# Scoring and searching half of the expert-key lists one stage earlier

### What does this kernel compute?

```python
def peer_ffn(x, wq, keys, u_tab, v_tab):   # 8 heads, 128 keys per side, top 16, x is (512, 1024)
    q = jnp.einsum('td,dn->tn', xt, wq).reshape(T, 8, 2, 128)
    s1 = jnp.einsum('thd,hkd->thk', q[:, :, 0], keys[0])
    s2 = jnp.einsum('thd,hkd->thk', q[:, :, 1], keys[1])
    v1, i1 = lax.top_k(s1, 16)
    v2, i2 = lax.top_k(s2, 16)
    cand = (v1[..., :, None] + v2[..., None, :]).reshape(T, 8, 256)
    top_s, pos = lax.top_k(cand, 16)
    gate = jax.nn.softmax(top_s, axis=-1)
    ...   # y[t] = sum over the chosen experts e of gate * gelu(u_e . x_t) * v_e
```

### What was edited?

Lists 0 to 7 are scored inside the query stage, between the products of its second pass, into banks 4 to 7; ScalarE copies the scores to space in the `far_rows` ring, which is free at that time. VectorE searches four of these lists for all four token tiles and the other four for tile 0 there (five of eight searches), and the remaining three at the start of the routing. The keys are loaded before the last block of query weights. The routing scores and searches only lists 8 to 15, its scores, exponentials and transposes have new places between the chunks, and the transposes of the last tile come before the last four chunks rather than after them.

```diff
@@ query_stage
                         load(2)
+                        sp.wait_ge(s["x_out"], 16 * DT)
+                        sp.dma_start(keys[:], a["peer_keys"][layer]).then_inc(lists.keys_in, 16)
                         load(3)
-                        sp.wait_ge(s["x_out"], 16 * DT)
                         load_next(sp)
...
+                        def early_scores(block):
+                            if block == 0:
+                                pe.wait_ge(lists.keys_in, 16)
+                                for parity in range(2):
+                                    pe.wait_ge(kept[parity], 4)
+                            for t in range(NT):
+                                if block:
+                                    pe.wait_ge(lists.kept, t + 1)
+                                for q in range(4):
+                                    mm = nc.tensor.matmul(bank[4 + t][:, q * P:(q + 1) * P], qT[:, block, q, t * P:(t + 1) * P],
+                                                          keys[:, 4 * block + q, :], start=True, stop=True)
+                                mm.then_inc(lists.scored, 1)
                         for n in range(8):
                             b, cols = n // 4, slice(n % 4 * P, (n % 4 + 1) * P)
+                            if n in (2, 3):
+                                early_scores(n - 2)
+                            if n >= 4:
+                                pe.wait_ge(lists.kept, NT + n - 3)
                             pe.wait_ge(kept[n % 2], n // 2 + 1)
...
+                        def keep_scores(block):
+                            for t in range(NT):
+                                act.wait_ge(lists.scored, NT * block + t + 1)
+                                copy(lists.scores[:, block, t].rearrange("p q n -> p (q n)"), bank[4 + t][:]).then_inc(lists.kept, 1)
+                        act.wait_ge(s["x_out"], 16 * DT)
+                        keep_scores(0)
+                        keep_scores(1)
                         for b in range(2):
                             keep(act, copy, 1, b, 0)
...
-                        for b in range(2):
-                            keep(dve, copy, 1, b, 1)
+                        for t in range(NT):
+                            lists.search(dve, link, 0, t)
+                        keep(dve, copy, 1, 0, 1)
+                        lists.search(dve, link, 1, 0)
+                        keep(dve, copy, 1, 1, 1)
@@ EarlyLists (new)
+    def search(self, dve, link, block, t):
+        V = self.nc.vector
+        dve.wait_ge(self.kept, NT * block + t + 1)
+        sc = self.scores[:, block, t]
+        at = slice(4 * block, 4 * block + 4)
+        best, ix = self.best[:, t, at], self.best_ix[:, t, at]
+        for n in range(4):
+            ins = V.max(best[:, n, 0:8], sc[:, n, :])
+        link(ins)
+        for n in range(4):
+            V.max_index(ix[:, n, 0:8], best[:, n, 0:8], sc[:, n, :])
+            ins = V.match_replace(sc[:, n, :], best[:, n, 0:8], sc[:, n, :], LOWEST)
+        link(ins)
+        for n in range(4):
+            ins = V.max(best[:, n, 8:16], sc[:, n, :])
+        link(ins)
+        for n in range(4):
+            ins = V.max_index(ix[:, n, 8:16], best[:, n, 8:16], sc[:, n, :])
+        link(ins)
@@ route_stage
+        CHUNKS = EC * AHEAD_ROUTE
+        SCORE_AT = {6: 1, 16: 2, 26: 3}
+        EXP_AT = {11: 0, 21: 1, 31: 2, 41: 3}
+        TURN_AT = {24: 1, 34: 2, 44: 3}
+        GATHER_AT = 18
...
-                pe.wait_ge(keys_in, 16)
                 score(0)
                 for c in range(LEAD):
                     ahead.multiply(pe, 0, c)
-                for t in range(NT - 1):
-                    chunks(ahead.multiply, pe, t, 0, 2)
-                    score(t + 1)
-                    chunks(ahead.multiply, pe, t, 2, TURN_AT)
-                    if t > 1:
-                        turn(t - 1, 4 * t + 12)
-                    chunks(ahead.multiply, pe, t, TURN_AT, PER_TILE)
-                chunks(ahead.multiply, pe, NT - 1, 0, TURN_AT)
-                turn(NT - 2, 4 * NT + 4)
-                chunks(ahead.multiply, pe, NT - 1, TURN_AT, PER_TILE)
+                for chunk in range(LEAD, CHUNKS):
+                    if chunk in SCORE_AT:
+                        score(SCORE_AT[chunk])
+                    if chunk in TURN_AT:
+                        turn(TURN_AT[chunk])
+                    ahead.multiply(pe, chunk // EC, chunk % EC)
                 ahead.multiply_for_next(pe, 0)
-                turn(NT - 1, 4 * NT + 4)
...
@@ vector, route_stage
+                for t in range(1, NT):
+                    early.search(dve, link, 1, t)
+                V.tensor_copy(bests[:, :, 0:FIRST, :], early.best)
+                link(V.tensor_copy(bests_ix[:, :, 0:FIRST, :], early.best_ix))
                 for t in range(NT):
-                    dve.wait_ge(sc_ready, 4 * t + 8)
+                    dve.wait_ge(sc_ready, BANKS * t + 2 * BANKS)
...   # the same search as before, over the 8 later lists in place of 16
```

More of the change, by code:

```diff
@@ L636, in _, with query_stage @@
                             peer_before.clear(pool)
-        def query_stage(layer, merged, early, keys, mixed, qT, load_next, raw, wo_in):
+        def query_stage(layer, merged, early, keys, mixed, qT, lists, load_next, raw, wo_in):
             with ExitStack() as ctx:
@@ L913, in load_next @@
                         def load_next(sp):
-                            sp.dma_start(keys[:], a["peer_keys"][layer]).then_inc(peer("rt_keys_in"), 16)
                             for r in range(2):
                                 load_u(sp, r)
-                        query_stage(layer, merged, far.rows, keys, mixed, qT, load_next, w_raw, wo_in)
+                        early_lists = EarlyLists(nc, far.rows, peer)
+                        query_stage(layer, merged, far.rows, keys, mixed, qT, early_lists, load_next, w_raw, wo_in)
                         projecting.close()
@@ L922, in build_program @@
                         u = (ur, uh, ul)
-                        route_stage(nc, a, layer, sb, peer, bank, qT, keys, (xh, xl), u, first_u("sp", NG_FULL + AHEAD_ROUTE),
-                                    ident, iota_row, rowT, listed, gateT, gate_part, far)
+                        route_stage(nc, a, layer, sb, peer, bank, qT, keys, early_lists, (xh, xl), u,
+                                    first_u("sp", NG_FULL + AHEAD_ROUTE), ident, iota_row, rowT, listed, gateT, gate_part, far)
                     storing = spread_stage(nc, a, layer, sb, peer, bank, (xh, xl), u, first_u("ex", 0), first_u("ex", 1), iota_row, rowT,
@@ L1357, in add, with __init__, route_stage @@
                                             in1=self.x[:], op0=ALU.mult, op1=ALU.add).then_inc(self.used, 1)
-def route_stage(nc, a, layer, sb, sem, bank, qT, keys, x, u, load_next, ident, iota_row, rowT, listed, gateT, gate_part,
+class EarlyLists:
+    BLOCKS = 2
+    LISTS = 4 * BLOCKS
+    def __init__(self, nc, rows, sem):
+        self.nc = nc
+        self.scores = rows[:, 0:4, :].rearrange("p (b t) (h n) -> p b (t h) n", b=self.BLOCKS, n=P).rearrange(
+            "p b (t q) n -> p b t q n", q=4)
+        self.best = rows[:, 4, 0:512].rearrange("p (t l k) -> p t l k", t=NT, k=TOPK)
+        self.best_ix = rows[:, 4, 512:1024].bitcast(U32).rearrange("p (t l k) -> p t l k", t=NT, k=TOPK)
+        self.keys_in = sem("rt_keys_in")
+        self.scored = sem("rt_early_scored")
+        self.kept = sem("rt_early_kept")
+    def search(self, dve, link, block, t):
[17 more added lines that the diff above has]
+        link(ins)
+def route_stage(nc, a, layer, sb, sem, bank, qT, keys, early, x, u, load_next, ident, iota_row, rowT, listed, gateT, gate_part,
                 far):
@@ L1367, in route_stage @@
     with ExitStack() as ctx:
[L1368 to L1371, removed]
+        FIRST = early.LISTS
+        LATER = N_LISTS - FIRST
+        BANKS = LATER // 4
+        sc = sb(ctx, "sc", [P, LATER, P])
+        sc2 = sb(ctx, "sc2", [P, LATER, P])
+        bests = sb(ctx, "best", [P, NT, N_LISTS, K])
+        bests_ix = sb(ctx, "best_ix", [P, NT, N_LISTS, K], U32)
         lists = sb(ctx, "lists", [P, 2, K, H])
@@ L1383, in route_stage @@
         total = sb(ctx, "total", [P, H])
-        keys_in = sem("rt_keys_in")
         scored = sem("rt_scored")
@@ L1417, in _ @@
                 pool.sem_inc(ahead.u_low, 4)
-                for chunk in range(EC * AHEAD_ROUTE):
-                    ahead.low(pool, chunk // EC, chunk % EC)
-                    if chunk == PER_TILE + 2:
+                for chunk in range(CHUNKS):
+                    if chunk == GATHER_AT:
                         for m in range(RING):
                             far.gather(pool, m)
+                    ahead.low(pool, chunk // EC, chunk % EC)
                 ahead.low_for_next(pool, 0)
@@ L1427, in score @@
                 def score(t):
-                    for j in range(4):
```

(53 more changed lines are left out.)

### What does the profiler show before the change?

The page is one execution under the profiler, slowest core; times in us unless marked ns, Lnnn a source line. Parts: engine busy times, 40 slices in busy tenths (PEclk is TensorE's granted clock), DMA queues, the critical chain, the costliest instruction groups (busy, mean ns, idle before and its releaser), DMA issues. The chain is left out here.

```text
span 3742.6 us, 53812 instructions
## 1 busy us (share of the span) xinstructions
PE 3677.8 (98%) x20266; PEld 3263.2 (87%) x20266; DVE 2776.2 (74%) x4663; ACT 1489.8 (40%) x2178; POOL 1022.2 (27%) x654
## 2 busy tenths in 40 slices
PE   9999999999999999999999999999999999999999
PEld 7878888999999999888888787889999999998887
DVE  5256635499988888898762665365999798888997
ACT  2254522344663333333322545233447643333332
POOL 1000000264005555554100000002640065555541
PEclk9999999999999999999999999999999999999999
DMA  4312524354789999999732225243537899999996
GB/s 159 117 63 70 172 84 141 113 185 159 217 259 372 365 360 337 361 414 388 299 130 95 75 67 172 76 146 115 204 144 232 274 368 364 359 344 358 406 389 240
DMA packets 323829, 860.20 MB, mean 230 GB/s; under 512 B 21056, under 2 KB 119360, under 8 KB 298432
## 3 DMA queue, kind: packets, MB, share of 16 engines
q1 hardware_dynamic: 249920, 589.39, 44.2%
q0 software_dynamic: 73728, 268.47, 18.8%
HBM read 763.41 MB, written 94.37 MB: 229 GB/s over the span
## 5 line engine op out<-in xcount | busy, mean ns | idle before, releaser
L97 PE MATMUL bank<-xT_low,u_high 128*128 128x384 f32 (+1 forms) x2144 | 731.6, 341 | 16.0 <-DVEq L2112 9.5
L99 PE MATMUL bank<-xT_high,u_low 128*128 128x384 f32 (+1 forms) x2144 | 725.3, 338 | 0.0
L98 PE MATMUL bank<-xT_high,u_high 128*128 128x384 f32 (+1 forms) x2144 | 725.2, 338 | 0.0
L97 PE MATMUL bank<-v_low,w_high 128*128 128x512 f32 x1536 | 598.2, 389 | 0.5 <-DVE v_low L2139 0.4
L99 PE MATMUL bank<-v_high,w_low 128*128 128x512 f32 x1536 | 598.1, 389 | 0.0
L98 PE MATMUL bank<-v_high,w_high 128*128 128x512 f32 x1536 | 598.0, 389 | 0.0
L1332 POOL DMA_INDIRECT far_rows<-peer_u_rows_dram,far_index x256 | 375.4, 1466 | 687.2 <-DVE far_dots L1338 633.8
L1264 POOL TENSOR_TENSOR u_low<-merged,u_high 128x1024 fp32r<-128x1024 f32 x96 | 244.1, 2556 | 1089.8 <-ACT u_high L1259 1089.8
L1332 POOL DMA_INDIRECT far_rows<-peer_v_dram,far_index x256 | 384.3, 1501 | 340.1 <-DVE x_far L1356 291.7
L2051 ACT ACTIVATE v_high<-v_raw 128x1024 fp32r<-128x1024 f32 x256 | 257.2, 1052 | 457.3 <-PE bank L99 411.0
L97 PEld LDWEIGHTS bank<-xT_low,u_high 128*128 128x128 f32 x2144 | 405.5, 189 | 22.9 <-DVEq L2112 10.1
(11 more groups left out here) (453 smaller groups left out, 6776.0 us busy)
## 6 DMA issues: line engine op xcount, KB each, us to landing
merged<-peer_u_dram SPq DMA_DIRECT2D x128, 1024.0 KB, 7.6
v_raw<-peer_v_dram SPq DMA_DIRECT2D x128, 1024.0 KB, 8.9
gates_scratch<-stage SPq DMA_DIRECT2D x24, 2048.0 KB, 8.7
G<-gates_scratch SPq DMA_DIRECT2D x64, 768.0 KB, 8.0
hidden_scratch<-ahead_hid SPq DMA_DIRECT2D x72, 384.0 KB, 2.8
hid<-hidden_scratch SPq DMA_DIRECT2D x36, 768.0 KB, 8.2
mg_raw<-w_merge_dram SPq DMA_DIRECT2D x28, 768.0 KB, 4.2
merged<-w_in_dram SPq DMA_DIRECT2D x20, 1024.0 KB, 6.1
```

The lines of the kernel that those rows point to most:

```text
L97: nc.tensor.matmul(out, lh, rl, start=first, stop=False)
L98: nc.tensor.matmul(out, lh, rh, start=False, stop=False)
L99: return nc.tensor.matmul(out, ll, rh, start=False, stop=last)
```

### How long did it take before?

| | |
|---|---|
| median of 3 runs | 3747.39 us |
| profiled execution, its own time | 3744.28 us |
| its span | 3742.6 us |
| TensorE products busy | 3677.8 us (98%) |
| TensorE weight loads busy | 3263.2 us (87%) |
| VectorE busy | 2776.2 us (74%) |
| ScalarE busy | 1489.8 us (40%) |
| GpSimd busy | 1022.2 us (27%) |
| mean granted clock of TensorE | 0.996 |

### What was predicted before the run?

TensorE was taken to bound both stages; +3.8 us at the routing's start, -1.3 us for VectorE's late result and -1.0 us at the end summed to +1.5 us, giving 3749 us, range 3743 to 3756.

### Did it help?

Run time went up by 0.84%.

The changed kernel takes 3776.86 us, median of six runs (3773.80 to 3780.44); the kernel before, on the same chip, 3746.36 us. The ratio is 1.0084 (95% interval 1.0073 to 1.0094): 30.5 us slower, outside the predicted range.

A forecast was written before the change was run, and what follows sets the result against it.

The forecast's parts named there:

- no difference: Whole kernel: time within 0.2% of the kernel before, chance 0.75; faster by over 0.2% 0.12, slower by over 0.2% 0.13.
- TensorE bounds both stages: Query stage and routing: TensorE busy without a gap; taking some 18 us off VectorE gives back about 1.3 us once.
- The scores are only moved, and fit into the query stage: Query stage: 16 lists cost TensorE 3.81 us per tile in either stage; banks empty some 2 us before TensorE needs them.
- The wait at the start: Routing's start: 1.9 us of scores left to cover GpSimd's first rounding; TensorE waits 1.9 us more per layer, +3.8 us.
- VectorE reaches the new turns about level, 0 to 2 us of stalls: New turns in the routing: VectorE arrives about level with TensorE, leaving 0 to 2 us of stalls per turn open.
- The clock: Behind the routing's end: a shorter gap may keep the clock up, 1.6 us gained per layer, time about 3742 us.
- the certain terms: Both layers together: routing's start +3.8 us, VectorE's late result -1.3 us, barrier at the end -1.0 us; sum +1.5 us.
- The open term: New turns in the routing: 0 to 2 us of stalls per turn, left open outside the sum of +1.5 us.

### Why was the prediction wrong?

I predicted 3749 us and no difference, and the kernel took 3776.9 us. The main cause: the change puts the turns, TensorE's transposes of the routed tiles, before chunks 24, 34 and 44 of the hidden rows, and VectorE has not routed the tiles by then. TensorE, which bounds this stage, stood still at four of six turns for 19.0 us, and behind each of the four waits it ran for a stretch at 1.2 in place of 2.4 GHz. With the turns and exponentials alone put back, and all early scores and searches kept, the kernel took 3749.4 us. With the turns alone merely one chunk later it took 3759.0 us, three chunks later 3750.6 us. With the turns and exponentials moved in the kernel before, and no early searches, it took 3797.5 us.

**TensorE bounds both stages: right.** Both kernels make 20266 products. Even with the roundings taken off GpSimd, so that VectorE was never late, the changed kernel took 3743.8 us against 3745.2 us of the kernel before: moving searches off VectorE had almost nothing to win. That part of "no difference" held. The best version found has the turns and exponentials in their old places, the scores of the second tile made right behind those of the first, and the last turn one chunk earlier than before; its ratio is 0.9996 (0.9987 to 1.0006).

**"The scores are only moved, and fit into the query stage": right.** The routing started 9.3 us later in layer 1. Of these, 2.3 us stood already ahead of the moved products (a rounding of query weights began at 661.56 in place of 659.31 us), and some 7 us are the products themselves, which the routing is rid of. In the last 80 us of layer 1's query stage TensorE waited nowhere, and all five searches ended before the last bank.

**The wait at the start: right.** The prediction had TensorE wait 1.9 us more per layer for GpSimd's first rounding, since half of the scores that covered it are gone; it waited 1.67 us in each. With the turns and exponentials in their old places the kernel took 3749.4 us; with this wait filled by the scores of the next tile as well, it vanished and the kernel took 3745.6 us.

**"VectorE reaches the new turns about level, 0 to 2 us of stalls": the step that failed.** The prediction named no arrival times for the two engines, took them as about level, and put the stalls at the turns at nothing in its sum. The stalls were 4.15, 0 and 4.15 us in layer 1 and 6.53, 0 and 4.15 us in layer 2. Halving the searches takes 9.4 us from a tile (from 19.2 to 9.8 us, first to last search instruction). The tiles of layer 1 took 55.2, 55.5, 55.8 and 49.3 us before and 44.4, 49.4, 44.7 and 47.9 us after: the first and third became 10.8 and 11.1 us shorter (the third of before held 2.9 us of waiting for a turn), the second and last only 6.1 and 1.4 us. The last tile of before had been cheap because GpSimd had less to do beside it (21.7 us of work; 30.3 us in the last tile of after). The next turn comes ten chunks and at most one score later, 43.4 us at full clock; tiles of 44.4 to 49.4 us cannot follow that. From the trace of the kernel before this could have been seen: the first turn stood at 861.41 us and its tile was routed at 829.1 us, 32 us of slack, and the new place spends eight chunks, 33 us at 4.14 us each. At the last turn VectorE was 1.28 us late already; the new place is five chunks earlier, 20.7 us, and the scores moved away bring TensorE there up to 7.6 us sooner, against some 18 us of searches taken off VectorE. By this estimate it is late by some 7 to 12 us there (the lower end takes off TensorE's new wait at the start and VectorE's old one of 2.9 us for a turn), where the prediction had it level; in layer 1 TensorE waited 8.3 us at the turns.

**Why VectorE's tiles did not shrink in full.** Some of its instructions, predicated copies above all, stand still until a rounding on GpSimd ends. A predicated copy of 128 columns took 1359 ns on average in the changed kernel and 304 ns with the roundings moved to ScalarE; the searches' MAX8, 278 ns, did not change. Which instructions are hit depends on where the roundings fall: in the kernel before, the copies of 128 columns took 304 ns too. Without roundings on GpSimd VectorE is busy about 41.6 us for a tile of the kernel before and 32.2 us for one of the changed kernel. Over the four tiles of layer 1 what it was busy above that came to 42.6 us before and 53.4 us after, so some 11 of the 37 us of searches taken off these tiles were lost again. The Trainium skill describes such a hold-up in "SBUF — State Buffer", section "Who interferes with whom": a VectorE instruction with two inputs from SBUF contends with a GpSimd instruction that reads SBUF, and the order of issue decides who waits. The traces agree for the predicated copies, by the 1359 and 304 ns. The number of inputs alone does not draw the line: MAX8 reads one and keeps its 278 ns, but a one-input TENSOR_SCALAR took 2429 ns in one case of four beside 215 to 221 ns in the others, and no run here separates the cause of that.

**The clock: seen only as an upside.** I had the half clock behind the routing's end on the list of what might be gained, and not what a new wait does to the clock. The upside came: the stretch of 3.4 us at the half clock behind each routing's end is gone, which gives back 1.7 us per layer where the prediction said 1.6. But in the 6 us behind the first wait at a turn the granted clock was 0.50, and the stretches at the half clock that begin in or behind the four waits add up to 23.9 us, in 17.6 of which TensorE is busy. At half the rate that costs 8.8 us, less the 3.4 us gained: 5.4 us net. When TensorE was given unused products to run through the waits, the stretches inside the routing went away in the profile, but the median fell by only 2.0 us, so no measured time confirms this share.

**The sum.** In the profiled executions, waits at the turns, 19.0 less 1.3 us, give +17.7 us; the start of the routing +3.3 us; its end, 4.0 to 1.6 us, -2.4 us; a first rounding in the stage behind, 1.2 to 2.9 us, +1.7 us, as TensorE comes to it sooner; and the half clock +5.4 us. That is 25.7 us of the 30.5 us between the medians (32.8 us between the two profiled spans). Short waits in other stages, mostly for roundings, are 5.0 us longer in this profile, those for query weights 2.2 in place of 0.6 us. With the turns back in their old places and the same query stage the latter are 0.6 us again, so they are not laid to the early work. The few us that are left stay unassigned.

**The range**, 13 us wide, was drawn from the certain terms. The open term, 0 to 2 us at each of six turns, could alone add 12 us by the prediction's own words, with a clock that may fall behind each wait besides. It was the largest risk and all on one side.

### What carries over to other kernels?

When an engine that bounds the kernel is given a fixed point at which it takes another's result, compare the two arrival times at that very point, tile by tile, and take the slowest tile, not the mean; a wait at such a point costs in full and comes again with every tile. Work taken off a second engine pays only where the first one was waiting for it, and moving the meeting points forward asks for more speed than that may give: here 51 us for the places alone, of which the lighter work earned back 21 us. Where short VectorE instructions share a stage with long GpSimd roundings, do not take their shortest time for granted: measure them in the stage, since moving the work changes which of them are held up.

### What did the runs show of the hardware?

A predicated copy of VectorE that takes 304 ns for 128x128 took 1359 ns on average beside GpSimd roundings of 2.58 us, and one of 128x512 took 2333 in place of 760 ns, while the one-input MAX8 of the searches in the same stretch did not change (278 and 279 ns).

After a TensorE wait of 4.15 us the granted clock was 0.50 over the 6 us from 834 us on; after a wait of 1.67 us behind a 1.35 us one, at the start of the routing, it stayed at 1.00. The length of the last wait alone does not decide: behind the 2.00 us at the end of layer 1's routing the clock fell to 0.50 in the kernel before (1.28 us of waiting stood just ahead of it), and stayed at 1.00 in the version with the start's wait filled, with the same 2.00 us.
